# A second mixer whose latent heads go in pairs and whose output projection is done in halves

**Profile.** The page is one execution under the profiler, slowest core; times in us unless marked ns, Lnnn a source line. Parts: engine busy times, 40 slices in busy tenths (PEclk is TensorE's granted clock), DMA queues, the critical chain, the costliest instruction groups (busy, mean ns, idle before and its releaser), DMA issues.

```text
span 1687.4 us, 23280 instructions
## 1 busy us (share of the span) xinstructions
PE 1355.7 (80%) x9160; PEld 866.6 (51%) x9160; DVE 581.6 (34%) x1276; ACT 438.2 (26%) x680; POOL 7.4 (0%) x14
## 2 busy tenths in 40 slices
PE   6998999889998877876979999998775656655555
PEld 5677888765544433433568898997511211212112
DVE  4523566463423223313364675663300100001001
ACT  4423687211111001101063334553210100000002
POOL 0000000000000000000000000000000000000000
PEclk9999999999999889989989999999888877878889
DMA  8887722939989999999964334444699999999995
GB/s 314 299 280 267 264 101 84 345 129 411 405 359 423 393 405 423 404 404 423 386 212 151 118 132 150 150 170 181 260 421 411 421 419 413 422 417 415 422 416 217
DMA packets 123017, 524.67 MB, mean 311 GB/s; under 512 B 9744, under 2 KB 12968, under 8 KB 81472
## 3 DMA queue, kind: packets, MB, share of 16 engines
q1 hardware_dynamic: 121344, 518.68, 77.5%
q0 software_dynamic: 1456, 4.51, 0.9%
q10 hardware_dynamic: 144, 0.44, 0.1%
HBM read 522.53 MB, written 2.63 MB: 311 GB/s over the span
## 4 chain that ended last, share of the span: by engine, by line
PE 55%; SPq 18%; DMA 18%; DVE 4%; issue 3%; ACT 2%; DVEq 0%; ACTq 0%; PEldq 0%
PE psum L1844 23%; SPq L600 11%; DMA ring<-in_w_up_e_dram 10%; PE psum L2177 9%; SPq L596 7%; PE psum L2150 3%; PE psum L2222 3%; DMA arena<-in_w_exp_down_dram 3%; PE psum L1851 2%; DMA arena<-in_w_exp_up_dram 2%; PE psum L2541 2%; DMA ring<-in_w_in_dram 2%; PE psum L2139 1%; DVE ring_r L1037 1%; PE psum L1925 1%
## 5 line engine op out<-in xcount | busy, mean ns | idle before, releaser
L1844 PE MATMUL psum<-arena_r,ring_r 128*128 128x256 f32 x3360 | 419.3, 285 | 28.9 <-DVE arena_r L1044 7.4
L1844 PEld LDWEIGHTS psum<-arena_r,ring_r 128*128 128x128 f32 x3360 | 407.2, 192 | 43.4 <-issue 18.4
L2177 PE MATMUL psum<-ring,arena 128*32 128x512 f32 (+1 forms) x1152 | 188.8, 639 | 68.5 <-DMA ring<-in_w_up_e_dram 67.8
L1037 DVE TENSOR_TENSOR ring_r<-ring,ring_r 128x1024 fp32r<-128x1024 f32 x156 | 181.9, 1220 | 140.1 <-ACT ring_r L681 139.0
L681 ACT ACTIVATE ring_r<-ring 128x1024 fp32r<-128x1024 f32 x156 | 153.4, 1049 | 85.7 <-DMA ring<-in_w_in_dram 50.0
L2541 PE MATMUL psum<-ring,arena 128*32 128x512 f32 x768 | 114.6, 731 | 64.5 <-DMA ring<-in_w_exp_up_dram 61.9
L2177 PEld LDWEIGHTS psum<-ring,arena 128*32 128x32 f32 (+1 forms) x1152 | 56.6, 127 | 183.8 <-issue 122.7
L2559 PE MATMUL psum<-ring,arena 128*32 128x512 f32 x384 | 67.9, 843 | 48.0 <-DMA ring<-in_w_exp_down_dram 46.0
L2541 PEld LDWEIGHTS psum<-ring,arena 128*32 128x32 f32 x768 | 24.0, 123 | 141.1 <-DMA ring<-in_w_exp_up_dram 88.7
L2222 PE MATMUL psum<-ring,arena 128*32 128x512 f32 (+1 forms) x576 | 92.9, 609 | 3.2 <-DVE arena L1450 2.2
L1787 DVE TENSOR_TENSOR arena<-arena,psum 128x256 f32<-128x256 f32 x16 | 6.7, 421 | 256.6 <-ACT arena L995 256.6
(11 more groups left out here) (397 smaller groups left out, 1249.1 us busy)
## 6 DMA issues: line engine op xcount, KB each, us to landing
ring<-in_w_gate_e_dram SPq DMA_DIRECT2D x64, 1024.0 KB, 12.9
ring<-in_w_up_e_dram SPq DMA_DIRECT2D x64, 1024.0 KB, 14.3
ring<-in_w_down_e_dram SPq DMA_DIRECT2D x64, 1024.0 KB, 16.5
ring<-in_w_exp_gate_dram SPq DMA_DIRECT2D x48, 1024.0 KB, 25.8
ring<-in_w_exp_up_dram SPq DMA_DIRECT2D x48, 1024.0 KB, 26.6
ring<-in_w_exp_down_dram SPq DMA_DIRECT2D x96, 512.0 KB, 15.3
ring<-in_w_in_dram SPq DMA_DIRECT2D x20, 2048.0 KB, 9.1
ring<-in_w_ada_dram SPq DMA_DIRECT2D x12, 2048.0 KB, 12.8
```

What stands on the lines that cost most here:

```text
L1037: V.tensor_tensor(lo, whole, hi.bitcast(F32), ALU.subtract).then_inc(w_low, 1)
L1844: ins = product(lambda a_, b_, k, first, last: mm(ps[:, t * T:(t + 1) * T], a_[:, k, c], b_[:, k, :], start=first, stop=last), w, x, arriving)
L2177: ins = mm(psum[c, 5, :], xg1[:, k, P * j + width * b:P * j + width * (b + 1)], gate[e][:, :, k, :], start=(k == 0), stop=(k == KT - 1))
```

**Old kernel.**

- time, median of 3 runs: 1693.38 us (1688.68 to 1693.47)
- the profiled execution: 1689.21 us, span 1687.4 us
- TensorE busy: 1355.7 us, 80% of the span
- VectorE, ScalarE busy: 581.6 us, 438.2 us
- 950 to 1000 us (latent heads): TensorE busy 48.94 of 50 us, VectorE 38.17, clock 1.00, 130 GB/s
- 1150 to 1200 us (memory attention, its projection): TensorE busy 43.28 of 50 us, VectorE 20.11, clock 1.00, 245 GB/s
- 1250 to 1300 us (second expert stage): TensorE busy 27.27 of 50 us, clock 0.84, 412 GB/s
- pieces of 2 MB fetched for the second expert stage: the eighth is issued at 1196.21 us, the ninth at 1220.68 us; the stage's first matmul on them starts at 1218.55 us

**Computes.**

```python
def mla_attention(q_nope, q_rope, k_nope, k_rope, v):      # 8 heads, 128 + 64 columns, values 128
    ...
        sc = (jnp.einsum("bqhd,bkhd->bhqk", qn_b, k_nope)
              + jnp.einsum("bqhr,bkr->bhqk", qr_b, k_rope))
        p = jax.nn.softmax(sc.astype(jnp.float32) * scale, axis=-1).astype(v.dtype)
        return jnp.einsum("bhqk,bkhd->bqhd", p, v)
...
def memory_cross_attention(h, m, w_q, w_kv, w_o):          # 4 heads of 256, 256 memory rows
    q = (h @ w_q).reshape(b, s, MEM_HEADS, MEM_HEAD_DIM)
    kv = (m @ w_kv).reshape(b, ml, 2, MEM_HEADS, MEM_HEAD_DIM)
    k, v = kv[:, :, 0], kv[:, :, 1]
    sc = jnp.einsum("bqhd,bkhd->bhqk", q, k).astype(jnp.float32) * (MEM_HEAD_DIM ** -0.5)
    p = jax.nn.softmax(sc, axis=-1).astype(v.dtype)
    o = jnp.einsum("bhqk,bkhd->bqhd", p, v).reshape(b, s, MEM_HEADS * MEM_HEAD_DIM)
    return o @ w_o
...
def second_block(x, mem, ...):
    ...
        x = x + (g_conv * y_conv + g_mla * y_mla) @ w_mix_out[l]
        x = x + memory_cross_attention(rmsnorm(x, norm_mem_g[l]), rmsnorm(mem, norm_memkv_g[l]),
                                       w_mem_q[l], w_mem_kv[l], w_mem_out[l])
        x = x + expert_choice_moe(rmsnorm(x, norm_moe_g[l]), w_router[l], w_exp_gate[l],
                                  w_exp_up[l], w_exp_down[l])
```

**Change tried.** The eight latent heads are taken as four pairs: the 128-row parts of both heads' scores, then the 64-row parts, in turn from partitions 0 to 63 and 64 to 127 and into two banks; the softmax of both follows, and four fills are spread over the pair. In memory attention the fourth query projection stands after the first two heads' scores, heads go in pairs, and the output projection of each 256 columns is done in two parts, heads 0 and 1 first, heads 2 and 3 at the end. The high part of a head's output is written from PSUM, and the low part is taken from PSUM too, so the buffer that held the output is no longer written and is free for expert weights earlier. The last scatter of each expert stage signals after each quarter of the residual rather than once.

```diff
-for _s in range(HEADS + 2):
-    if _s < HEADS:
-        JOBS += [f"ls{_s}", f"fill{2 * _s}"] if _s else ["fill0", "ls0"]
-    if 1 <= _s <= HEADS:
-        JOBS += [f"lp{_s - 1}"]
-    if _s < HEADS:
-        JOBS += [f"fill{2 * _s + 1}"]
-    if _s >= 2:
-        JOBS += [f"lo{_s - 2}"]
+JOBS += ["fill0"]
+for _p in range(HEADS // 2):
+    _a, _b, _f = 2 * _p, 2 * _p + 1, 4 * _p
+    JOBS += [f"ls{_a}", f"ls{_b}"] + [f"fill{_f + _n}" for _n in ((0, 1) if _p else (1, 2))]
+    JOBS += [f"lp{_a}"] + ([f"fill{_f + 2}"] if _p else []) + [f"lp{_b}"] + ([] if _p else [f"fill{_f + 3}"]) + [f"lo{_a}"]
+    JOBS += ([f"fill{_f + 3}"] if _p else []) + [f"lo{_b}"]
 JOBS += [f"conv{j}" for j in range(4)] + [f"mla{j}" for j in range(4)] + ["mix0", "mix1", "mix2", "mix3"]
-JOBS += ["mq0", "ms5", "mq1", "row5", "mq2", "mq3"]
-JOBS += ["mS0", "mS1"]
-for _s in range(MEMH):
-    JOBS += [f"mP{_s}"] + ([f"mS{_s + 2}"] if _s + 2 < MEMH else []) + [f"mO{_s}"]
-JOBS += ["mo0", "mo1", "mo2", "mo3", "ms6", "logit2", "gN0", "row6", "route2", "gN1", "gN2", "gN3"]
+JOBS += ["mq0", "ms5", "mq1", "row5", "mq2", "mS0", "mS1", "mq3", "mP0", "mP1", "mS2", "mS3", "mO0", "mO1"]
+JOBS += ["mP2", "mo0", "mP3", "mO2", "mo1", "mO3", "mo2", "mo3"]
+JOBS += ["ms6", "logit2", "gN0", "row6", "route2", "gN1", "gN2", "gN3"]
...
-        ORDER2 = (0, 1, "first added", 2, 3, 4, 5, "second added")
+        ORDER2 = (0, 1, "first added", "second added", 2, 3, 4, 5)
...
+            for p in range(HEADS // 2):
+                h0, h1 = 2 * p, 2 * p + 1
+                latent_exp(h0)
+                latent_exp(h1)
+                high(kb + 4 + h0)
+                copy_out(f"lp{h0}", at_pT[0])
+                high(kb + 4 + h1, (0, 1))
+                copy_out(f"lp{h1}", at_pT[1])
+                copy_out(f"lo{h0}", oT[:, h0, :], full(act, f"lo{h0}")[:, 0:T])
+                high(kb + 4 + h1, (2, 3))
+                copy_out(f"lo{h1}", oT[:, h1, :], full(act, f"lo{h1}")[:, 0:T])
...
+            mo_hi = PARTS["mo"][0]
+            def memory_high(h):
+                A(mo_hi[:, 2 * h:2 * h + 2, :], full(act, f"mO{h}").rearrange("p (k t) -> p k t", t=T), ACT.Copy).then_inc(x_high, 1)
             memory_exp(0)
             memory_exp(1)
-            for s in range(MEMH):
-                copy_out(f"mP{s}", at_pT[s % 2])
-                if s + 2 < MEMH:
-                    memory_exp(s + 2)
-                copy_out(f"mO{s}", moT[:, 2 * s:2 * s + 2, :], full(act, f"mO{s}").rearrange("p (k t) -> p k t", t=T))
-                for h in {0: (), 3: (2, 3)}.get(s, (s - 1,)):
-                    evacuated(act, f"mO{h}")
-                    A(PARTS["mo"][0][:, 2 * h:2 * h + 2, :], moT[:, 2 * h:2 * h + 2, :], ACT.Copy).then_inc(x_high, 1)
             high(kb + 20)
+            copy_out("mq3", mqT[:, 6:8, :], full(act, "mq3").rearrange("p (k t) -> p k t", t=T))
+            copy_out("mP0", at_pT[0])
+            copy_out("mP1", at_pT[1])
+            memory_exp(2)
+            memory_exp(3)
+            memory_high(0)
+            memory_high(1)
+            copy_out("mP2", at_pT[0])
+            copy_out("mP3", at_pT[1])
+            memory_high(2)
+            memory_high(3)
...
+                if gate is None:
+                    dve.wait_ge(scattered2, 4 * TURNS2 + j + 1)
+                else:
+                    dve.wait_ge(scattered, j + 1)
...
+            for p in range(HEADS // 2):
+                pair = (2 * p, 2 * p + 1)
+                for s in pair:
+                    softmax_max(f"ls{s}", s, (MLA_NOPE + MLA_ROPE) ** -0.5)
+                for s in pair:
+                    softmax_norm(f"ls{s}", s)
+                low_part(kb + 4 + 2 * p)
+                fill_out(4 * p)
+                fill_out(4 * p + 1)
+                low_part(kb + 5 + 2 * p)
+                fill_out(4 * p + 2)
+                fill_out(4 * p + 3)
...
+            mo_hi32, mo_lo = PARTS["mo"][0].bitcast(F32), PARTS["mo"][1]
+            for pair in ((0, 1), (2, 3)):
+                for s in pair:
+                    softmax_max(f"mS{s}", s)
+                for s in pair:
+                    softmax_norm(f"mS{s}", s)
+                if pair[0] == 0:
+                    low_part(kb + 20)
+            for h in range(MEMH):
+                ps = full(dve, f"mO{h}").rearrange("p (k t) -> p k t", t=T)
+                dve.wait_ge(x_high, 4 * PART_AT["mo"] + h + 1)
+                k = slice(2 * h, 2 * h + 2)
+                frees(V.tensor_tensor(mo_lo[:, k, :], ps, mo_hi32[:, k, :], ALU.subtract), f"mO{h}")
+            evacuated(dve, "mO3")
+            dve.sem_inc(x_low, 4)
...
+            for j in range(4):
+                scatter1(2, 2 * j, 2 * j + 2).then_inc(scattered, 1)
...
+            def latent_scores(p):
+                pair = (2 * p, 2 * p + 1)
+                ps = [start(f"ls{s}") for s in pair]
+                for i, s in enumerate(pair):
                     for t in range(TT):
-                        mm(ps[:, t * T:(t + 1) * T], qnT[:, s, t * P:(t + 1) * P], knT[:, s, :], start=True, stop=False)
-                        ins = mm(ps[:, t * T:(t + 1) * T], low[r:r + 64, 4 + s // 2, t * P:(t + 1) * P], low[r:r + 64, 3, :],
-                                 start=False, stop=True)
-                    done(ins, f"ls{s}")
-                    if s:
-                        fill(2 * s)
-                if 1 <= s <= HEADS:
-                    h = s - 1
-                    pe.wait_ge(at_p_ready, HEADS + h + 1)
-                    ps = start(f"lp{h}")
-                    for k in range(TT):
-                        for t in range(TT):
-                            ins = turn(ps[:, k * T + t * P:k * T + (t + 1) * P], at_p[h % 2][:, t * T + k * P:t * T + (k + 1) * P], ident)
-                    done(ins, f"lp{h}")
-                if s < HEADS:
-                    fill(2 * s + 1)
-                if s >= 2:
-                    h = s - 2
-                    ps = start(f"lo{h}")
-                    evacuated(pe, f"lp{h}")
-                    for k in range(TT):
-                        ins = mm(ps[:, 0:T], vN[:, k, h * MLA_V:(h + 1) * MLA_V], at_pT[h % 2][:, k * T:(k + 1) * T],
-                                 start=(k == 0), stop=(k == TT - 1))
-                    done(ins, f"lo{h}")
+                        mm(ps[i][:, t * T:(t + 1) * T], qnT[:, s, t * P:(t + 1) * P], knT[:, s, :], start=(t == 0), stop=False,
+                           skip_group_check=True)
+                for t in range(TT):
+                    for i, s in enumerate(pair):
+                        r = slice(64 * i, 64 * i + 64)
+                        ins = mm(ps[i][:, t * T:(t + 1) * T], low[r, 4 + p, t * P:(t + 1) * P], low[r, 3, :],
+                                 start=False, stop=(t == 1), skip_group_check=True)
+                        if t == 1:
+                            done(ins, f"ls{s}")
+            def latent_turn(h):
+                pe.wait_ge(at_p_ready, HEADS + h + 1)
+                ps = start(f"lp{h}")
+                for k in range(TT):
+                    for t in range(TT):
+                        ins = turn(ps[:, k * T + t * P:k * T + (t + 1) * P], at_p[h % 2][:, t * T + k * P:t * T + (k + 1) * P], ident)
+                done(ins, f"lp{h}")
+            def latent_out(h):
+                ps = start(f"lo{h}")
+                evacuated(pe, f"lp{h}")
+                for k in range(TT):
+                    ins = mm(ps[:, 0:T], vN[:, k, h * MLA_V:(h + 1) * MLA_V], at_pT[h % 2][:, k * T:(k + 1) * T],
+                             start=(k == 0), stop=(k == TT - 1))
+                done(ins, f"lo{h}")
+            fill(0)
+            pe.wait_ge(rope_done, 3)
+            for j in range(4):
+                evacuated(pe, f"qn{j}")
+                evacuated(pe, f"kn{j}")
+                evacuated(pe, f"v{j}")
+            for p in range(HEADS // 2):
+                h0, h1 = 2 * p, 2 * p + 1
+                latent_scores(p)
+                for f in ((0, 1) if p else (1, 2)):
+                    fill(4 * p + f)
+                latent_turn(h0)
+                if p:
+                    fill(4 * p + 2)
+                latent_turn(h1)
+                if not p:
+                    fill(4 * p + 3)
+                latent_out(h0)
+                if p:
+                    fill(4 * p + 3)
+                latent_out(h1)
...
+            def memory_project(j, w, heads):
+                hi, lo = PARTS["mo"]
+                ps = start(f"mo{j}") if heads[0] == 0 else bank(f"mo{j}")
+                for t in range(2):
+                    c = slice((2 * (j % 2) + t) * P, (2 * (j % 2) + t + 1) * P)
+                    for k in range(2 * heads[0], 2 * heads[-1] + 2):
+                        evacuated(pe, f"mO{k // 2}")
+                        for i, (a_, b_) in enumerate(((w[0], hi), (w[0], lo), (w[1], hi))):
+                            ins = mm(ps[:, t * T:(t + 1) * T], a_[:, k, c], b_[:, k, :], start=(t == 0 and k == 0 and i == 0),
```

(125 more changed lines are left out.)

**Estimate beforehand.** The prediction took TensorE to bound the kernel from 880 to 1194 us and weight traffic of about 415 GB/s the second expert stage. It summed 6 + 5 + 2 = 13 us off 1693.4, so 1681 us, range 1675 to 1688.

**After the run.** Change in run time: -0.28%.

The kernel after takes 1687.12 us, median of 20 runs (1679.63 to 1692.23); beside them the kernel before took 1691.67 us (1688.41 to 1693.50). The ratio is 0.9972, 95% interval 0.996 to 0.9984: 4.6 us less, where 13 were forecast.

What follows compares the result with a forecast made beforehand.

Steps and rivals of the forecast that it cites:

- TensorE binds, and what it saves passes to the end: From 880 to 1194 us TensorE bounds; its saving starts the second expert stage earlier and should pass whole to the end.
- the cheaper scores: Latent heads: paired scores change shape once instead of four times, row halves may overlap; about 2.9 us a pair against 4.8.
- The term of 6 us: Latent heads: four pairs save 7 us at best, 4 if the row halves don't overlap; 6 taken.
- its way to the other side: Latent pairs: VectorE's softmax, fills and convolution tiles delay probabilities; TensorE waits 4 us or more in several pairs; 1697 us; slower 0.04.
- Memory attention: TensorE's waits of 3.2 + 1.4 + 0.9 us for softmax and copies get work ahead; 5 of 5.5 us saved.
- The end: Last scatter: signalling by quarters leaves only the last of eight adds behind it; 2 us saved.
- The 16 scatter matmuls of the prediction: At the end, eight adds of 2.74 us were said to wait for all 16 scatter matmuls of 3.72 us.
- The finer signal after the first expert stage: After the first expert stage VectorE is busy with weight parts until the adds start, so this gives nothing.

**Why most terms of the prediction held and its sum did not.**

13 us were forecast and 4.6 came. The main cause is that regrouping the latent heads in pairs made TensorE wait 2.8 and 3.6 us in the first pair and run at half clock behind it, which ate the 6 us that the pairs were to bring. That 1687.1 us still lies within the forecast range of 1675 to 1688 is luck: the kernel before took 1691.7 us beside it, and the forecast counts from 1693.4 us.

**Right: TensorE binds, and what it saves passes to the end.** The second expert stage was said to begin earlier by what TensorE saves, and to take as long as before. It took 448.2 us before and 448.1 after, and between 448.0 and 448.2 in every run, though it began anywhere from 1209.2 to 1220.4 us. One reading behind it is too high: TensorE was said to be busy in 47 to 49 of every 50 us from 880 to 1194 us, but from 1150 to 1200 us, in memory attention, it was 43.28.

**Right: the cheaper scores.** A pair of heads was to need 2.9 us instead of 4.8, by one change of shape (128-row matmuls, then 64-row ones) and by row halves that run side by side. It takes 2.9 us, and eight half-row records go in 1.06 us, where eight full-row ones take 1.8. The Trainium skill ("TensorEngine Tiling (Array Packing)", Key Properties) says that a change of the tiling mode drains TensorE, and (Theoretical Speedup) that tiling for a dimension of 64 or less can be up to twice as fast. The trace agrees: 0.13 us a record side by side against 0.23 us, 1.7 times as fast, and 0.60 us from step to step where the shapes alternate against 0.46 us where they do not.

**Wrong, and the main cause: that the latent pairs would bring 6 us.** The term of 6 us counted the cheaper scores and put the waits that the new order brings at nothing. As built the pairs cost: with the heads one by one as before, and the rest of the change kept, the kernel took 1681.8 us, and with the pairs 1688.4 us beside it. In the profiles the latent stretch is the same either way, 128.6 us with pairs and 128.8 with single heads, so what the cheaper scores save is lost in the first pair; how the 6.6 us lie behind and ahead of it is told under what stays open. The new order puts the softmax of both heads ahead of the splitting of the next weight piece, and TensorE wants that piece one fill (one independent projection of 48 matmuls) later: it waits 2.8 us. Then VectorE takes the third fill, fill 2, out of PSUM only behind the low part of the piece after it, whose high part stands behind a copy of head 0's output on ScalarE, and the second pair's scores need fill 2's bank: 3.6 us. With just those two places of the first pair in another order, on ScalarE and VectorE alone, the kernel took 1676.0 us, ratio to before 0.9906 (0.9889 to 0.9923), 12.4 us below the kernel after; the latent stretch fell from 128.6 to 120.7 us. Each place by itself took away its own wait: with only the weight piece earlier the kernel took 1682.1 us, with only the bank freed earlier 1682.6 us, and the kernel before 1691.3 us beside both. Against single heads, the pairs in that order bring 8.1 us in the latent stretch and 5.9 us in the time, as 1.8 us more go in the routing; that 5.9 is so near the forecast 6 is in part luck. The prediction named late work of VectorE as its way to the other side, but laid it on the softmax and eight convolution tiles, in several pairs. The later pairs show no such wait; what was late is the order in two in-order queues, while VectorE sat idle for 8.4 and 4.9 us. Ahead of the run it could be read from the diff: fill 2 had come behind one head's softmax, with another head's scores ahead of it.

**Missing: the clock behind a wait.** The sum counted only time at the full clock. In the kernel after, TensorE fell to half speed after the wait of 2.8 us: a fill took 7.50 us and not 5.87, and 110 us later a projection took 12.99 us and not 11.44. With the weights alone early, both went, and the second pair's scores behind the 3.6 us wait took 5.7 us and not 2.9; in the kernel after, with both waits, these scores ran at the full clock. So the dip came behind whichever of the two waits stood first, and the 6.5 us of waits cost 9.5 us up to the router: 267.4 us from the latent heads' start to the router's first matmul, 257.9 with both waits gone. Why the second dip stands 110 us behind the first wait, and why it is absent where only the 3.6 us wait was left, was not tried.

**Memory attention: right, sized a little low.** 5 us were forecast of 5.5 us of waits, with other work put between the heads; the stretch went from 57.9 to 51.5 us, 6.5 less. The waits for the copies and the softmax are gone, and the wait for a head's low part, which the sum had left out, fell from 0.5 to 0.2 us; the last 0.7 us was not traced.

**The end: 2 us forecast, 2.6 measured** (20.6 to 18.0 us, one profile each), as the adds begin 1.17 us after the last scatter's start and not 3.76 us. The 16 scatter matmuls of the prediction are 8, in 16 records, which changes nothing in the sum; and 1693.4 less 13 is 1680.4, not 1681. The finer signal after the first expert stage gives nothing, as said: from the scatter's start to the next projection it is 5.3 us before and 5.4 after.

**What stays open.** From the start of the latent heads on, the profile of the kernel after is 6.4 us shorter than that of the kernel before, and 4.7 us longer up to there, in work that the change does not touch. Of the 12.4 us between the kernel after and the one with the changed order, the stretches up to the router show 9.5. The rest of 2.9 us lies in stretches that differ from execution to execution: the start until the latent heads took 921.2 to 926.8 us in the seven profiles, and the end 18.0 and 22.1 us in two profiles of one and the same kernel, with the last scatter at 3.72 and 6.18 us. Whether such ends are commoner with the waits in place, the runs cannot tell. Of the 6.6 us between the kernel after and the one with single heads, the profiles show 1.5 us in the branch projections, which is the second dip, and 1.8 us in the routing: there 16 records take 3.79 us in all five profiles of kernels with pairs, to within 0.02 us, and 2.05 us in both with single heads (granted clock 0.50 and 1.00). It takes 26.2 us even with both waits gone, so it is not their doing; whether the pairs or the moment at which the routing begins bring it was not tried. The rest lies in the start and the end.

**What to carry to other kernels.**

When work is paired or regrouped on the busiest engine, follow the first group by itself through every helper's queue: what must be ready for the next step, and what now stands ahead of it. A wait that sits behind an idle helper is an order problem: here two moves of existing work, and none added, took 12.4 us off. A wait on a dense TensorE stretch can cost more than its length, by the clock behind it; 6.5 us of waits cost 9.5 here, which is one case and no rule. And judge the parts of a change one by one: the other parts had brought 9.8 us, and the sum hid it.

**What was not expected of the hardware.**

A wait of only 2.8 us in a stretch where TensorE was otherwise busy was followed by a spell at 1.2 GHz (granted clock 0.72 as a mean of 6 us, a fill of 7.50 us for 5.87), in all three profiles that have that wait (the kernel after, twice, and the one with only the bank freed earlier); the idle time of 1.8 us ahead of the branch projections, which all seven profiles have, was followed by one only in those same three. The Trainium skill ("TensorE: Matmul & The Clock Gate", Part 1: The HAM clock gate) says that the clock is gated by how busy TensorE has recently been; the dip behind the wait agrees, with 7.50 us for 5.87. With the same instructions up to there, the stretch ahead of the latent heads differed by up to 5.6 us between profiles; in those of the kernel before and the kernel after the granted clock was 0.86 and 0.80 from 125 to 150 us, and 1.00 and 0.93 from 375 to 400 us. A gain of a few microseconds in one profile of this kernel is therefore read by stretches between the same instructions, not by the span.
